# The gate stage without engine loops, the whole first table in two products, and two norms by column halves

## The edit

The gate stage is written out item by item, and all 128 items of the first table take the two-matmul form, so that VectorE adds the halves (item_sum) and ScalarE copies the low half and takes the gelu of each item by itself (wide_item) also among the gates. The 56 chunks are spread over items 67 to 124; the first one-hots are made at item 64. The first four low parts of the second table are made by VectorE within the last four items. The order of the banks puts the two extra ones (6 and 7), which are free once the scores are done, at items 51 and 52 instead of 49 and 50. One gather of GpSimd moves behind its first four splits of the stage. The norms take their sums by halves of the columns, each half as soon as its bank is done, ScalarE takes the root with the constant as its bias, the first key item's low part goes to VectorE, and GpSimd waits with one split until the first norm is through. At the end the sparse rows are added in the middle of the last blocks.

```diff
-HOT_END = NK // 4 - 1
-HOT_AT = HOT_END - TD // 16
+CHUNKS = TD // 4
+GATES_AT = [67 + n * 59 // CHUNKS for n in range(CHUNKS)]
+CHUNK_OF = {j: n for n, j in enumerate(GATES_AT)}
...
-W0, W1 = 54, 4 * HOT_AT - 2
+W0, W1 = 54, 66
 EARLY = 8
-WIDE = 4 * HOT_AT
-U_BANKS = (2, 0)
 IJG_ITEM = 54
 EXP_ITEM = 50
-U_BANK = [0, 1, 2] * 16 + [0, 6, 7, 1, 2, 0, 6, 7, 1, 2, 0, 6, 7, 1, 2, 0, 1, 2, 0, 1]
+U_BANK = [0, 1, 2] * 16 + [0, 1, 2, 6, 7] * 3 + [0, 1, 2] * 21 + [0, 1]
...
+        sums_ps = PS[:, 3, 0:4 * KEPT].rearrange("p (j a) -> p j a", a=4)
+
+        def u_rests(j):
+
+            return spare[:, j % 2, 0:TD // (S - TD), TD:S]
+
+        def u_part(j, part_):
+
+            return PS[:, U_BANK[j], part_ * TD:part_ * TD + TD].rearrange("p (a s) -> p a s", s=S - TD)
...
-            for n in range(keys * RING, (keys + 1) * RING):
-                pool.wait_ge(w_hi, n + 1)
-                nc.gpsimd.tensor_tensor(low_of(n), RAW[:, n % RING, :], plain(high_of(n)), ALU.subtract).then_inc(w_lo, 1)
+            pool.wait_ge(w_lo, FIRST["keys"] + 1)
+            pool.wait_ge(w_hi, FIRST["keys"] + 2)
+            nc.gpsimd.tensor_tensor(low_of(FIRST["keys"] + 1), RAW[:, (FIRST["keys"] + 1) % RING, :],
+                                    plain(high_of(FIRST["keys"] + 1)), ALU.subtract).then_inc(w_lo, 1)
+            for n in range(FIRST["keys"] + 2, (keys + 1) * RING):
+                if n == FIRST["keys"] + 3:
+                    pool.wait_ge(sem("x2_ready"), 2 * NT)
+                split_low(n, n % RING)
...
-            for n in range(EARLY + ROWS):
+            for n in range(EARLY + ROWS - 1):
                 gather(n)
             pool.wait_ge(w_lo, U0 + W1)
-            with pool.Fori((U0 + W1) // RING, full) as i:
+            for n in range(U0 + W1, U0 + W1 + RING):
+                split_low(n, n % RING)
+            gather(EARLY + ROWS - 1)
+            with pool.Fori((U0 + W1) // RING + 1, full) as i:
...
+            def squares(k, t):
+
+                c = 2 * k + t
+                act.wait_ge(sem("mean_ready"), c + 1)
+                A(LNS[:, t, :], (HY if k else H)[:, t, :], ACT.Square, bias=ST[:, 84 + c:85 + c], scale=D ** -0.5,
+                  accum_out=ST[:, 92 + c:93 + c]).then_inc(sem("var_ready"), 1)
+                act.wait_ge(sem("var_ready"), c + 1)
+                A(ST[:, 96 + c:97 + c], ST[:, 92 + c:93 + c], ACT.Sqrt, bias=eps_c[:, 2:3]).then_inc(
+                    sem("sq_ready"), 1)
...
             def wide_item(j):
 
+                if j in CHUNK_OF:
+                    rest_high(CHUNK_OF[j])
+                if j + 1 in CHUNK_OF:
+                    hot_lows(CHUNK_OF[j + 1])
                 act.wait_ge(w_used, U0 + j + 1)
-                nc.scalar.copy(rest_u[:, j % 2, :], PS[:, U_BANK[j], TD:2 * TD]).then_inc(sem("u_rest"), 1)
+                nc.scalar.copy(u_rests(j), u_part(j, 1)).then_inc(sem("u_rest"), 1)
                 if j:
                     hidden(j - 1)
                 split_high_dyn(U0, j // RING * RING + RING + j % RING, j % RING)
...
+            for j in range(IJG_ITEM, NK):
                 wide_item(j)
-            hidden(WIDE - 1)
-
-            u_body(HOT_AT, parks=0)
-            with act.Fori(HOT_AT + 1, HOT_END) as i:
-                u_body(i, parks=1)
-            rest_high(TD // 16 - 1, 3)
+                for q in range(CHUNKS // 2):
+                    if GATES_AT[2 * q + 1] + 1 == j:
+                        park(q)
+                if j == NK - 2:
+                    act.wait_ge(sem("gated"), CHUNKS)
+                if j >= NK - 2:
+                    c_high(j + 2 - NK)
+            hidden(NK - 1)
...
+            def gates_of(n):
+
+                if n >= 2:
+                    wait("gated", n - 1)
                 for g in range(2):
-                    pe.wait_ge(sem("hot_low"), 8 * i + (2 * c + g + 1))
+                    wait("hot_low", 2 * n + g + 1)
                     for a in range(2):
-                        last = mm(PS[:, 4 + 2 * (c % 2) + g, a * 2 * NK:(a + 1) * 2 * NK], hot_i[:, g, a, :],
+                        last = mm(PS[:, 4 + 2 * (n % 2) + g, a * 2 * NK:(a + 1) * 2 * NK], hot_i[:, g, a, :],
                                   hot_j[:, g, a, :, :], start=True, stop=True)
                     last.then_inc(sem("hot_used"), 1)
...
-            def u_body(i, gates=range(0)):
-                for c in range(4):
-                    slot = (U0 + c) % RING
-                    if c % 2 == 0:
-
-                        if isinstance(i, int) and i == HOT_AT:
-                            wait("u_out", late_at("u_out", WIDE - 2 + c // 2))
-                        else:
-                            pe.wait_ge(sem("u_bank_free"), 2 * i + (c // 2 - 1 - 2 * HOT_AT))
-                    pe.wait_ge(w_lo, 4 * i + (U0 + c + 1))
-                    for k in range(KC):
-                        if k == KC // 2 and c in gates:
-                            gates_behind(i, c)
-                        wh, wl = WH[:, slot, k * P:(k + 1) * P], WL[:, slot, k * P:(k + 1) * P]
-                        last = split([(wh, XH[:, k, 0:TD]), (wh, XL[:, k, 0:TD]), (wl, XH[:, k, 0:TD])],
-                                     PS[:, U_BANKS[c // 2], (c % 2) * S:(c % 2) * S + TD], k == 0, k == KC - 1)
-                    last.then_inc(w_used, 1)
...
                 for k in range(KC):
+                    if k == KC // 2 and j in CHUNK_OF:
+                        gates_of(CHUNK_OF[j])
                     mm(both, WH[:, slot, k * P:(k + 1) * P], XHL[:, :, k, 0:TD], start=(k == 0), stop=False)
                     last = mm(PS[:, U_BANK[j], 0:TD], WL[:, slot, k * P:(k + 1) * P], XH[:, k, 0:TD], start=False,
                               stop=(k == KC - 1))
@@ -1844,12 +1808,8 @@
                     last = tp(PS[:, 4 + a // 2, (a % 2) * S + t * P:(a % 2) * S + (t + 1) * P], ijg[:, t, a, :],
                               ident[:, :])
             last.then_inc(sem("ijg_mm"), 1)
-            for j in range(IJG_ITEM, WIDE):
+            for j in range(IJG_ITEM, NK):
...
-                second_tile = mm(PS[:, 2 * g + 1, k], dense_y[:, ch, P:S], unit[:, :], start=(ch % 4 == 0), stop=False)
+                second_tile = mm(PS[:, 2 * g + 1, k], dense_y[:, ch, P:S], unit[:, :], start=False,
+                                 stop=(ch % 4 == 3))
                 if ch == KC - 1:
                     first_tile.then_inc(sem("tile_done"), 1)
+                if ch % 4 == 3:
+                    second_tile.then_inc(sem("tile_done"), 1)
...
+                if ch in (3, 6):
+                    sparse_back(ch // 4)
                 if ch >= 3:
                     back(ch - 3)
             for ch in range(KC - 3, KC):
                 back(ch)
-            sparse_back(0)
-            sparse_back(1).then_inc(sem("tile_done"), 1)
...
+            def norm_sum(k, t, g, alpha):
+
+                part_ = (HY if k else H)[:, t, g * 512:(g + 1) * 512]
+                V.scalar_tensor_tensor(part_, part_, alpha, PS[:, 2 * g + t, :], ALU.mult, ALU.add,
+                                       accum_out=ST[:, 80 + 2 * t + g:81 + 2 * t + g]).then_inc(sem("norm_sums"), 1)
+
+            def norm_mean(k, t, sums):
+
+                c = 2 * k + t
+                both = ST[:, 80 + 2 * t:81 + 2 * t], ST[:, 81 + 2 * t:82 + 2 * t]
+                wait("norm_sums", late_at("norm_sums", sums))
+                V.tensor_scalar(ST[:, 84 + c:85 + c], both[0], both[1], -1.0 / D ** 1.5, ALU.add, ALU.mult).then_inc(
+                    sem("mean_ready"), 1)
+                link(V.tensor_scalar(ST[:, 88 + c:89 + c], both[0], both[1], -1.0 / D, ALU.add, ALU.mult))
+
+            def norm_rows(k, t, gain, shift, ready):
 
                 H_ = HY if k else H
                 c = 2 * k + t
-                m, var, r = ST[:, 88 + c:89 + c], ST[:, 92 + c:93 + c], ST[:, 96 + c:97 + c]
-                halves = [slice(g * 512, (g + 1) * 512) for g in range(2)]
-                for g in range(2):
-                    last = V.scalar_tensor_tensor(H_[:, t, halves[g]], H_[:, t, halves[g]], alpha, PS[:, banks[g], :],
-                                                  ALU.mult, ALU.add, accum_out=ST[:, 80 + 2 * t + g:81 + 2 * t + g])
-                link(last)
-                V.tensor_scalar(m, ST[:, 80 + 2 * t:81 + 2 * t], ST[:, 81 + 2 * t:82 + 2 * t], -1.0 / D, ALU.add,
-                                ALU.mult).then_inc(sem("mean_ready"), 1)
-                wait("mean_ready", c + 1)
-                wait("ln_landed", landed)
-                V.scalar_tensor_tensor(XS[:, t, :], H_[:, t, :], m, gain[:, :], ALU.add, ALU.mult)
-                wait("var_ready", c + 1)
-                mean_eps(r, var, 1.0 / D, LN_EPS)
+                r = ST[:, 96 + c:97 + c]
+                V.scalar_tensor_tensor(XS[:, t, :], H_[:, t, :], ST[:, 88 + c:89 + c], gain[:, :], ALU.add, ALU.mult)
...
             for t in range(NT):
+                for g in range(2):
+                    if t == 0:
```

(234 more changed lines are left out.)

36 lines of the change are left out of this document (7 added, 29 removed).

## The computation

```python
def _layer_norm(x, g, b):
    xf = x.astype(jnp.float32)
    mu = jnp.mean(xf, axis=-1, keepdims=True)
    var = jnp.mean(jnp.square(xf - mu), axis=-1, keepdims=True)
    return ((xf - mu) * lax.rsqrt(var + LN_EPS) * g + b).astype(x.dtype)
...
    def block(xb):                       # _peer: 8 heads, 16 experts of 16384 for each token and head
        q = (xb @ w_q).reshape(t, PEER_HEADS, 2, PEER_HALF)
        s = jnp.einsum('thpd,hpkd->thpk', q, sub_keys).astype(jnp.float32)
        top_s, top_i = lax.top_k(s, K)
        ...
        best_s, best_pos = lax.top_k(cand_s.reshape(t, PEER_HEADS, K * K), K)
        idx = jnp.take_along_axis(cand_i.reshape(t, PEER_HEADS, K * K), best_pos, axis=-1)
        gate = jax.nn.softmax(best_s, axis=-1).astype(xb.dtype)
        h = jax.nn.gelu(jnp.einsum('thkd,td->thk', u_table[idx], xb), approximate=False)
        return jnp.einsum('thk,thkd->td', gate * h, v_table[idx])
...
        x = _layer_norm(DN_ALPHA * x + merged @ w_o[l], ln1_g[l], ln1_b[l])
        x = _layer_norm(DN_ALPHA * x + _peer(x, ...), ln2_g[l], ln2_b[l])
```

## Baseline

| | |
|---|---|
| time, median of 3 runs | 1360.4 us (1359.88 to 1362.55) |
| the profiled execution, time and span | 1363.96 us, 1362.2 us |
| busy share of TensorE, VectorE, ScalarE, GpSimd | 97%, 71%, 62%, 62% |
| the chain that ended last | TensorE 59%, VectorE 15%, GpSimd 13% |
| the first norm, first sum to last row on VectorE | 583.09 to 594.2 us |
| scores of the experts done, exponential begins on ScalarE | 775 us, 779.97 us |
| items of the gate stage on TensorE | 831 to 1022.4 us |
| second table on TensorE | 1022.9 to 1343.6 us |
| last norm on VectorE | 1350.02 to 1359.06 us |

### Profiler output for the unedited kernel

One profiled execution on the slowest core, in us unless ns is written; L12 is line 12 of the kernel. 1 busy time (PEld: TensorE's weight loads), 2 busy tenths in 40 slices (PEclk: granted clock), 3 DMA queues, 4 the chain that ended last, 5 costly groups with the idle time before them and its releaser, 6 DMA issues.

```text
span 1362.2 us, 27738 instructions
## 1 busy us (share of the span) xinstructions
PE 1324.9 (97%) x9386; PEld 1195.9 (88%) x9386; DVE 963.1 (71%) x2068; ACT 839.5 (62%) x1541; POOL 843.5 (62%) x410
## 2 busy tenths in 40 slices
PE   8999999999999999989999999999999999999996
PEld 7877888888898777878999889999998999999996
DVE  3784884023775564453899786999987888888885
ACT  5475776345774665556666657888874555555553
POOL 7885888887675631877999848777762222243420
PEclk9999999999999999989999999999999999999999
DMA  6644566664553521665666687666667999889992
GB/s 205 204 132 136 168 189 197 199 190 155 168 158 109 157 79 48 195 195 166 186 211 206 202 312 247 206 195 205 202 208 281 340 346 335 316 318 328 334 331 91
DMA packets 83991, 287.80 MB, mean 211 GB/s; under 512 B 9672, under 2 KB 10056, under 8 KB 83784
## 3 DMA queue, kind: packets, MB, share of 16 engines
q1 hardware_dynamic: 64832, 232.34, 52.6%
q0 software_dynamic: 9216, 33.56, 6.2%
q10 hardware_dynamic: 9864, 20.85, 4.3%
HBM read 277.23 MB, written 9.44 MB: 210 GB/s over the span
## 4 chain that ended last, share of the span: by engine, by line
PE 59%; DVE 15%; POOL 13%; issue 9%; DMA 2%; ACT 1%; POOLq 0%; ACTq 0%; SPq 0%; DVEq 0%
PE PS L1223 25%; PE PS L1866 15%; POOL WL L497 12%; PE PS L1867 7%; PE PS L1786 2%; PE PS L1268 2%; DVE PS L2557 2%; PE PS L1269 1%; PE PS L1605 1%; DVE PS L2538 1%; DVE tv L2553 1%; DMA RAW<-weights 1%; DMA stage_odd<-gates_rest 1%; DVE bv L2553 1%; DVE PS L2586 1%
## 5 line engine op out<-in xcount | busy, mean ns | idle before, releaser
L497 POOL TENSOR_TENSOR WL<-RAW,WH 128x1024 fp32r<-128x1024 f32 x294 | 709.0, 2425 | 234.0 <-ACT WH L592 180.9
L1866 PE MATMUL PS<-CHL,WH 128*128 128x448 f32 x1024 | 323.2, 376 | 2.6 <-DVE CHL L2663 2.6
L1867 PE MATMUL PS<-CHL,WL 128*128 128x224 f32 x1024 | 271.2, 265 | 0.0
L592 ACT CAST WH<-RAW 128x1024 fp32r<-128x1024 f32 x184 | 191.1, 1047 | 106.7 <-PE PS L1223 96.8
L1223 PE MATMUL PS<-XHL,WH 128*128 128x224 f32 (+1 forms) x1440 | 252.1, 278 | 2.2 <-DVE XHL L1967 1.5
L1126 ACT CAST WH<-RAW 128x1024 fp32r<-128x1024 f32 x128 | 134.9, 1054 | 152.3 <-PE PS L1867 99.5
L1223 PEld LDWEIGHTS PS<-XHL,WH 128*128 128x128 f32 x1440 | 220.6, 192 | 5.6 <-issue 3.4
L1866 PEld LDWEIGHTS PS<-CHL,WH 128*128 128x128 f32 x1024 | 192.8, 188 | 17.8 <-DVE CHL L2663 2.5
L1223 PE MATMUL PS<-XHL,WL 128*128 128x224 f32 (+1 forms) x720 | 199.4, 277 | 0.0
L1867 PEld LDWEIGHTS PS<-CHL,WL 128*128 128x128 f32 x1024 | 196.1, 191 | 0.0
L2738 DVE TENSOR_TENSOR WL<-RAW,WH 128x1024 fp32r<-128x1024 f32 x128 | 156.7, 1224 | 43.3 <-ACT WH L1126 42.9
(11 more groups left out here) (440 smaller groups left out, 2437.7 us busy)
## 6 DMA issues: line engine op xcount, KB each, us to landing
RAW<-weights SPq DMA_DIRECT2D x438, 512.0 KB, 3.7
gates_rest<-stage ACTq DMA_DIRECT2D x28, 256.0 KB, 2.2
stage<-gates_rest ACTq DMA_DIRECT2D x7, 512.0 KB, 9.4
stage_odd<-gates_rest ACTq DMA_DIRECT2D x7, 512.0 KB, 8.6
H<-x SPq DMA_DIRECT2D x2, 512.0 KB, 4.8
LG<-rows ACTq DMA_DIRECT2D x2, 512.0 KB, 5.6
LB<-rows ACTq DMA_DIRECT2D x2, 512.0 KB, 7.2
x<-H ACTq DMA_DIRECT2D x1, 1024.0 KB, 5.7
```

The lines of the kernel that those rows point to most:

```text
L497: nc.gpsimd.tensor_tensor(WL[:, slot, :], RAW[:, slot, :], plain(WH[:, slot, :]), ALU.subtract).then_inc(w_lo, 1)
L592: nc.scalar.copy(high_of(n), RAW[:, slot, :]).then_inc(w_hi, 1)
L1866: mm(PS[:, ch, 0:2 * TD], wh, CHL[c][:, :, :].rearrange("p a t -> p (a t)"), start=start, stop=False)
L1867: return mm(PS[:, ch, 0:TD], wl, CHL[c][:, 0, :], start=False, stop=stop)
```

## Expected

VectorE was taken to bound the gate stage at 3.53 us per item. 14 us lost there and 9 us won back elsewhere were summed to +5 us: 1364.5 us, between 1354 and 1374.

## Timing with the edit

Slower: a run takes 0.68% more time than it did.

The changed kernel takes 1368.2 us (median of 6 runs, 1367.25 to 1372.36) against 1361.28 us: ratio 1.0068, 95% interval 1.0055 to 1.0081, slower. The two medians lie 6.9 us apart; the ratio stands for 9.3 us, its interval for 7.5 to 11.0. The profiled execution took 1367.5 us, its span 1365.7 us.

What follows compares the result with a forecast made beforehand.

Steps and rivals of the forecast that it cites:

- Both engines full at the start: Gate items of the first table: TensorE and VectorE both full, 136.00 and 135.99 of 136 us.
- VectorE's added sum: Gate items: one more sum per item, 0.33 us with its issue, on 3.20 us per chunk; VectorE sets a 3.53 us pace.
- The stage's loss of 14 us: Gate stage, from the middle of item 67 to its end: 208 us against 194 before, 14 us lost.
- two items without a chunk: Gate stage: VectorE waits for TensorE in these two items, adding some 4.5 us.
- The 9 us won back: Gather 2.5 us, bank order about 2, first norm 2.5 and last norm 2: together 9 us saved.
- a new order of the PSUM banks: Way into the gate stage: the banks in another order spare the wait for the scores, about 2 us.
- moving one of GpSimd's gathers behind its first splits: Way into the gate stage: gather stands 5.9 us ahead of the first split; moving one saves about half, 2.5 us.
- The first norm's pass: First norm: 2.5 us shorter, since the 2.23 us pass shrinks without GpSimd beside it and half the sums come early.
- The last norm: Last norm, at the end of the kernel: gets shorter by 2 us.

## Afterwards

### Why the prediction was right, and which step failed

**Both engines full at the start: right.** In a window of 136 us among the gates TensorE and VectorE had both been busy for 136 us. The prediction took VectorE's 3.20 us for a chunk of gates, added the new sum of the two halves, 0.33 us, and let 3.53 us set the pace although TensorE's item would be cheaper. Measured were 0.30 and 3.50 us, and TensorE fell to 127.7 busy us of 136.

**Main cause: VectorE's added sum.** With that sum alone left out the kernel took 1355.25 us, 0.34% less than the kernel before instead of 0.68% more: the sums cost 1.0% of 1360 us, about 14 us (1.0068 less 0.9966). With ScalarE's added copy left out and the sum kept it took 1367.97 us, no less than with the copy (1368.2), so the cause is not ScalarE's round trip. With three products back and everything else of the change kept it took 1352.94 us, so the written-out stage is not the cause either.

**The stage's loss of 14 us: too high.** Counted from item 66 to the first matmul of the second table it was 10.4 us. The forecast gave the way from the first chunk to the last 198.5 us, 55 steps at 3.53 and 4.5 for two items without a chunk. It took 194.6: the steps cost 3.50, and the two items about 2.1 together. From the first chunk to the last VectorE took 16.3 us more than before (194.6 against 178.3), but the chunks now begin two items earlier, at item 67, and cover time that was spent ahead of them before.

**The 9 us won back: this step failed.** The way into the gate stage (the entry, from the first norm to item 66 of the first table) was to give 7 us: 2.5 by the first norm, 2 by a new order of the PSUM banks, 2.5 by moving one of GpSimd's gathers behind its first splits. Up to the exponential of the scores it gave 5.0 us, more than the 4.5 forecast for the norm and the banks: 1.8 until the scores were done, and 3.2 by the banks, which also spared TensorE a stretch of 3.4 us at half of its clock. But item 66 was out only 0.9 us earlier. GpSimd's gather was misread: the first subtraction behind it stood at 820.33 us and not at 822.69, so moving the gather could spare 1.6 us and not 2.5. And the move had a price that was not in the sum: GpSimd's first subtraction now falls on VectorE's last dot product of the entry, which took 3.75 us instead of 1.23. TensorE waited 3.65 us for what hung on it, and then ran at a granted clock of 0.51 for 3.4 us. With the gather put back the dot product was short, but the subtraction began 3.1 us later, TensorE waited 2.4 us for it, with 0.50 of its clock behind that, and the time was the same (ratio 1.0068). The Trainium skill says why two such instructions get into each other's way: by "SBUF — State Buffer", section "Who interferes with whom", a VectorE instruction with two SBUF inputs contends with a GpSimd instruction that reads SBUF, and the second one blocks until the first is through. The trace agrees in that the dot product is longer by 2.5 us, about the length of one such subtraction (2.40).

**The first norm's pass: wrong reason.** The norm was to get shorter by 2.5 us, in part because its 2.23 us pass would shrink without GpSimd beside it. The pass went to 1.80 us and the other tile's from 1.69 to 2.10, 3.9 us in sum both times, with GpSimd's subtractions still beside them. What was won until the scores were done is 1.8 us; no run parts it by its causes.

**The last norm: right, but given back.** The last norm was to win 2 us. From VectorE's last sum of the second table to the last row it took 8.6 us instead of 10.7, the 2 us forecast. The products of the sparse rows, moved in between the last blocks, lengthened the eight sums ahead of it from 7.9 to 9.7 us. The two together are worth 0.3 us.

**Why the total still came out near.** The forecast, +5 us, was 14 lost less 9 won (7 at the entry, 2 at the last norm). The traces show 10.4 lost, less 0.9 won at the entry and 0.3 at the end. Two terms were too large, on opposite sides, and the one on the winning side by more, so the loss was larger than forecast. That errors of 3.6 and 7.8 us partly cancelled is luck. The sum itself has a slip: 5 us on top of the 1360.4 us before are 1365.4, not 1364.5.

### What to carry to other kernels

Where two engines are both full, a form that is cheaper on one and dearer on the other is priced on the other: 0.30 us for each of 56 chunks decided here, whatever TensorE saved. What the change wins elsewhere is followed to the point where the next engine takes it over; here 5 us at the exponential were 0.9 us some 50 us later. A wait of TensorE can cost more than its length: behind waits of 1.85, 3.65 and 2.40 us its granted clock was 0.50 or 0.51 for 3.4 us, and a pair of products took 0.59 us instead of 0.31. Not every wait has this price: in the run without the sum the wait at the same place, 2.77 us, left it at 1.00. A cost read from the chain of waits is checked in the engine's own timeline, where what stands directly behind an instruction is seen.

### What the runs showed of the hardware that was not expected

One VectorE instruction of 128x1024 float32 with both inputs in SBUF took 3.75, 3.76 and 3.44 us in three traces where GpSimd's subtraction began within 0.3 us of it, against 1.22 us alone. In all three it ended 1.09 us behind the end of the subtraction. So did the long passes of the first norm, 1.08 to 1.09 us behind it, in all six traces: in these cases, how long such an instruction takes is set by when GpSimd's ends. In the trace where the subtraction began 0.53 us behind it, it took 1.22 us, and the subtraction 2.95 us instead of 2.40.

In two of the three long cases the records give VectorE the earlier start, by 0.26 us, and in the third GpSimd by 0.04 us; it was VectorE that was held up in all three. By the Trainium skill, "SBUF — State Buffer", section "Who interferes with whom", the one that issues first gets the shared ports for the whole instruction and the other is blocked. The recorded starts do not show this order in the first two; whether a recorded start lies behind the claim of the ports, no run here shows.
